# Order of the first loads, engine of the mixer's squares, and precedence of the last tile in a two-layer hybrid decoder trunk

**Profiler page.** One profiled execution on the slowest core, in us unless ns is written; L12 is line 12 of the kernel. 1 busy time (PEld: TensorE's weight loads), 2 busy tenths in 40 slices (PEclk: granted clock), 3 DMA queues, 4 the chain that ended last, 5 costly groups with the idle time before them and its releaser, 6 DMA issues.

```text
span 1597.4 us, 29940 instructions; the slowest of 8 cores (1593.8 to 1597.4 us)
## 1 busy us (share of the span) xinstructions
PE 1530.8 (96%) x9907; PEld 919.8 (58%) x9947; DVE 1183.6 (74%) x2232; ACT 787.4 (49%) x1563; POOL 496.7 (31%) x567
## 2 busy tenths in 40 slices
PE   3998999999799999999999999999999999999996
PEld 2655778778455555555555555555555555555553
DVE  1726767766898877787889765578977788888785
ACT  2525655555654444353467422345643444444676
POOL 3223444501722222221354400123421322222464
PEclk9999999999999999999999999999999999999998
DMA  9981000004350700700520240430410410700114
GB/s 169 180 157 37 2 2 2 2 1 57 56 88 1 119 1 1 103 17 1 73 35 1 34 73 1 66 54 1 67 35 1 65 35 1 119 1 1 43 43 127
DMA packets 52264, 74.81 MB, mean 47 GB/s; under 512 B 2064, under 2 KB 40336, under 8 KB 52112
## 3 DMA queue, kind: packets, MB, share of 16 engines
q0 software_dynamic: 38272, 55.66, 23.4%
q1 hardware_dynamic: 13840, 17.23, 4.0%
HBM read 120.16 MB, written 8.39 MB: 80 GB/s over the span
## 4 chain that ended last, share of the span: by engine, by line
PE 89%; DVE 4%; issue 2%; ACT 2%; DMA 2%; POOL 0%; DVEq 0%; ACTq 0%; POOLq 0%
PE B L335 88%; DVE CX L365 2%; DMA RA<-l_w_in 2%; ACT SC L351 1%; PE B L339 1%; DVE SC L355 1%; DVE SC L365 0%; DVE X L365 0%; DVE RA L355 0%; DVE X L355 0%; ACT L351 0%; ACT RA L351 0%; ACT B L351 0%; POOL SC L355 0%; DVE CX L360 0%
## 5 line engine op out<-in xcount | busy, mean ns | idle before, releaser
L335 PE MATMUL B<-CX,RA 128*128 128x413 bf16 (+3 forms) x5760 | 991.0, 325 | 17.7 <-DVE SC L365 7.2
L335 PEld LDWEIGHTS B<-CX,RA 128*128 128x128 bf16 x5760 | 560.3, 98 | 396.4 <-issue 27.5
L365 DVE SCALAR_TENSOR_TENSOR SC<-B,vecs,SC 128x411 f32<-128x411 f32 (+1 forms) x880 | 551.8, 643 | 78.5 <-ACT SC L351 40.7
L355 POOL TENSOR_TENSOR SC<-SC 128x411 bf16<-128x411 bf16 (+7 forms) x353 | 337.1, 958 | 680.8 <-ACT SC L351 385.3
L351 ACT ACTIVATE SC<-B,vecs 128x411 f32<-128x411 f32 (+2 forms) x448 | 308.6, 693 | 419.9 <-PE B L335 416.9
L335 PE MATMUL B<-SC,RA 128*128 128x411 bf16 (+3 forms) x2372 | 425.9, 327 | 1.1 <-DVE SC L355 1.1
L355 DVE TENSOR_TENSOR X<-X,B 128x411 f32<-128x411 f32 (+3 forms) x436 | 250.7, 582 | 107.3 <-PE B L335 104.3
L335 PEld LDWEIGHTS B<-SC,RA 128*128 128x128 bf16 x2372 | 229.8, 98 | 163.4 <-issue 1.3
L351 ACT ACTIVATE SC<-SC 128x411 bf16<-128x411 f32 (+8 forms) x484 | 195.2, 418 | 57.7 <-DVE SC L365 44.5
L351 ACT ACTIVATE SC<-B 128x512 bf16<-128x512 f32 (+8 forms) x128 | 67.1, 526 | 168.7 <-PE B L335 157.7
L351 ACT ACTIVATE SC<-X 128x411 bf16<-128x411 f32 (+6 forms) x152 | 87.1, 595 | 42.8 <-DVE X L355 28.2
(11 more groups left out here) (69 smaller groups left out, 721.7 us busy)
## 6 DMA issues: line engine op xcount, KB each, us to landing
RA<-l_w_up POOLq DMA_DIRECT2D x10, 1536.0 KB, 20.3
RA<-l_w_down POOLq DMA_DIRECT2D x5, 1536.0 KB, 31.9
X<-xm SPq DMA_DIRECT2D x7, 1024.0 KB, 14.8
RA<-l_w_in POOLq DMA_DIRECT2D x7, 1024.0 KB, 17.4
RA<-l_w_up POOLq DMA_DIRECT2D x4, 1280.0 KB, 17.8
y<-X SPq DMA_DIRECT2D x3, 1644.0 KB, 8.4
X<-xp POOLq DMA_DIRECT2D x8, 512.0 KB, 33.5
RA<-l_w_in POOLq DMA_DIRECT2D x2, 2048.0 KB, 72.2
```

The source lines that it names most:

```text
L335: P.add("pe", lambda e: e.matmul(out, lhsT=lhsT, rhs=rhs, start=start, stop=stop), reads, writes, cost=cost or max(0.026, free(out) / 2400.0))
L355: P.add(eng, lambda e: e.tensor_tensor(out=out, in0=in0, in1=in1, op=op), reads, writes, cost=cost)
L365: P.add("dve", lambda e: e.scalar_tensor_tensor(out=out, in0=in0, scalar=scalar, in1=in1, op0=op0, op1=op1), reads, writes, cost=0.16 + 0. ...
```

**Timings so far.**

| | before |
|---|---|
| time, median of 3 runs | 1597.83 us (1597.47 to 1598.69) |
| time of the profiled execution | 1598.9 us |
| span of its slowest core | 1597.4 us (cores 1593.8 to 1597.4) |
| TensorE busy | 1530.8 us (96%) |
| DVE busy | 1183.6 us (74%) |
| ACT busy | 787.4 us (49%) |
| GpSimd busy | 496.7 us (31%) |
| chain that ended last | TensorE 89%, DVE 4%, issue 2%, ACT 2%, DMA 2% |

**Computes.**

```python
def step(carry, xs):
    C, n, m = carry
    qb, kb, vb, li, lf = xs
    b = jnp.cumsum(lf, axis=-1)
    logD = b[..., :, None] - b[..., None, :] + li[..., None, :]
    logD = jnp.where(causal, logD, -jnp.inf)
    inter = b + m[..., None]
    m_t = jnp.maximum(inter, jnp.max(logD, axis=-1))
    Dm = jnp.exp(logD - m_t[..., None])
    sc = jnp.exp(inter - m_t)
    sk = jnp.einsum('bhtd,bhsd->bhts', qb, kb) * Dm
    num = jnp.einsum('bhts,bhsv->bhtv', sk, vb) + sc[..., None] * jnp.einsum('bhtd,bhdv->bhtv', qb, C)
    den = jnp.sum(sk, axis=-1) + sc * jnp.einsum('bhtd,bhd->bht', qb, n)
    hb = num / jnp.maximum(jnp.abs(den), jnp.exp(-m_t))[..., None]
    ...

def short_conv_mixer(x, w_in, conv_w, conv_b, w_out):
    ...
    y = causal_dwconv(cgate * xin, conv_w, conv_b)
    return (bgate * y) @ w_out

def conv_ffn(x, w_up, conv_w, conv_b, w_down):
    u = causal_dwconv(x @ w_up, conv_w, conv_b)
    gate = u[..., :D_FF]
    val = u[..., D_FF:]
    return (jax.nn.silu(gate) * val) @ w_down

    ...
    for i in range(DEPTH):
        mixer = mixers[i % N_MIXERS]
        x = x + mixer(rmsnorm(x, mix_norms[i]), *mix_params[i])
        x = x + conv_ffn(rmsnorm(x, ffn_norms[i]), *ffn_params[i])
    return rmsnorm(x, final_norm)
```

**Modification.** Loads: the identity and the gate weights come in one small float32 load (ini) and are cast by DVE; the vectors and constants are split into what is needed at once and the rest; the first tile of x is loaded by itself, then the key weights, then the second tile, and every later load waits until an earlier one has landed (the list of gates). A dummy Ln stands on ACT at the start. Mixer: from the third unit on, the squares of the norm are made by ACT and added by DVE. The early norms of tiles 1 and 2 of the first ConvFFN square on ACT and sum in PSUM on TensorE. Tail: the down projection, adds and norm of the last tile have precedence (boost), six PSUM banks serve its down projection, bank 3 its norm, GpSimd takes feature blocks 0, 2, 4 of the last scaling, and tiles 3 and 4 are stored in four pieces each. Renamed keys (vec2, cft, cbm, xk) only follow the split loads.

```diff
@@ -29,13 +29,14 @@
 XB = 413
 
 V_G = 0
-V_FC = 40
-V_SC = V_FC + 352
-V_HN = V_SC + 32
+V_HN = 40
 V_BG = V_HN + 8
 V_FLAG = V_BG + 8
 V_PM = V_FLAG + 1
-NV = V_PM + 1
+NVE = V_PM + 1
+V_FC = NVE
+V_SC = V_FC + 352
+NV = V_SC + 32
 
 
 class Instr:
...
@@ -459,7 +459,7 @@
         ZT = [odd[:, 512 * i:512 * (i + 1)] for i in range(8)]
         pjunk = [C_f[:, 512 * i:512 * (i + 1)].bitcast(BF16) for i in range(2)]
         kw_keys = ["pkw%d" % i for i in range(NPC)]
-        xt_keys = ["xt%d" % i for i in range(NPC // 2)]
+        xt_keys = ["xt%d" % i for i in range(NPC // 2)] + ["xt_low"]
         ZT_keys = ["ZT%d" % i for i in range(8)]
         for U in range(2):
             for vb in range(8):
@@ -474,9 +474,12 @@
             P.alias["Cf%d" % h] = ["pj%d" % (h // 2)]
 
 
-        def load_xt(m):
+        def load_xt(m, gate):
             out = X[:, m, XH:XW].bitcast(BF16).rearrange("p (c d) -> p c d", c=2)
-            DMA("pool", out, xp[256 * m:256 * (m + 1), :].rearrange("(c p) d -> p c d", p=128), [], ["xt%d" % m], "xt%d" % m)
+            DMA("pool", out, xp[256 * m:256 * (m + 1), :].rearrange("(c p) d -> p c d", p=128), [gate], ["xt%d" % m], "xt%d" % m)
+
+        def xk(i):
+            return "xt%d" % (i // 2) if i != NPC - 2 else "xt_low"
 
         units = [dict(c0=0, n=264, off=PAD, lcs=[0, 128, 256])]
         for k in range(7):
@@ -487,24 +490,35 @@
 
         def load_x(U):
             c0, n = units[U]["c0"], units[U]["n"]
-            DMA("sp", X[:, :, c0:c0 + n], xmv[:, :, c0:c0 + n], [] if U > 1 else ["xt%d" % (4 - 2 * U)], xkeys(c0, c0 + n), "xld%d" % U,
+            DMA("sp", X[:, :, c0:c0 + n], xmv[:, :, c0:c0 + n], [("xt2", "xt0", "w_v", "w_q")[U]] if U < 4 else [], xkeys(c0, c0 + n), "xld%d" % U,
                 after=xt_keys if c0 >= XH else ())
 
-        DMA("pool", cb[:], cb_d, [], ["cb"], "cb")
-        load_xt(7)
-        DMA("pool", Wg, w0v[:, :, 3072:3080], [], ["w_g"], "w_g")
-        for hf in range(2):
-            DMA("pool", Wqk[:, 4 * hf:4 * hf + 4, 512:1024], w0v[:, 4 * hf:4 * hf + 4, 512:1024], [], ["w_k%d" % hf], "w_k%d" % hf)
+        ini = odd[:, 3584:3968].bitcast(F32)
+        DMA("sp", ini, ini_d, [], ["ZT7"], "ini")
+        DMA("sp", vec[:, 0:NVE], vec_d[:, 0:NVE], [], ["vec"], "vec")
+        DMA("sp", cf[:, 128:384], cf_d[:, 128:384], [], ["cf"], "cf")
+        for i in (NPC - 1, NPC - 2):
+            if i == NPC - 2:
+                for hf in range(2):
+                    DMA("pool", Wqk[:, 4 * hf:4 * hf + 4, 512:1024], w0v[:, 4 * hf:4 * hf + 4, 512:1024], [], ["w_k%d" % hf], "w_k%d" % hf)
+            DMA("pool", xt[i], xp[128 * i:128 * (i + 1), :], [], [xk(i)], xk(i))
+        CP(cb[:, 0:128], ini[:, 0:128], ["ZT7"], ["cb"])
+        CP(Wg, k3(ini[:, 128:192], KC), ["ZT7"], ["w_g"])
+        gates = [xk(15), "w_k0", "w_k1", "xt_low", "xt6", "xt5", "xt4", "xt3", "xt2", "xt1", "xt0", "w_v", "w_q", "slot1a"]
         for m in range(6, -1, -1):
-            load_xt(m)
-        DMA("pool", Wv, w0v[:, :, 1024:2048], [], ["w_v"], "w_v")
-        DMA("pool", Wqk[:, :, 0:512], w0v[:, :, 0:512], [], ["w_q"], "w_q")
-        DMA("pool", Wo, w0v[:, :, 2048:3072], [], ["slot1a"], "slot1a")
-        DMA("pool", Wout, kview(w0_out), [], ["slot1b"], "slot1b")
+            load_xt(m, gates[6 - m])
+        DMA("sp", vec[:, NVE:NV], vec_d[:, NVE:NV], ["xt4"], ["vec2"], "vec2")
+        DMA("sp", cf[:, 0:128], cf_d[:, 0:128], ["xt4"], ["cft"], "cft")
+        DMA("pool", cb[:, 128:256], cb_d, [gates[6]], ["cbm"], "cbm")
+        DMA("pool", Wv, w0v[:, :, 1024:2048], [gates[7]], ["w_v"], "w_v")
+        DMA("pool", Wqk[:, :, 0:512], w0v[:, :, 0:512], [gates[9]], ["w_q"], "w_q")
+        DMA("pool", Wo, w0v[:, :, 2048:3072], [gates[10]], ["slot1a"], "slot1a")
+        DMA("pool", Wout, kview(w0_out), [gates[11]], ["slot1b"], "slot1b")
         load_x(0)
         load_x(1)
 
         MEMSET("dve", lacc, 0.0, ["lacc"])
+        ACT(dab[:, 0:1], lacc[:, 0:1], AF.Ln, ["lacc"], ["dab"], bias=1.0)
         MEMSET("pool", xn[0][:, :, 0:PAD], 0.0, ["xn0_%d" % kc for kc in range(KC)])
         MEMSET("pool", qT[0][:, :, 0:PAD], 0.0, ["qT0_%d" % h for h in range(4)])
         MEMSET("pool", kT[0][:, :, 0:PAD], 0.0, ["kT0_%d" % h for h in range(4)])
...
@@ -577,12 +591,20 @@
                 def f():
                     P.lbl = "normU_sq(%d)" % U
                     xin, xk, b2 = X[:, kc, c0:c0 + n], xkeys(c0, c0 + n, [kc]), kc % 2
+                    if U < 2:
+                        if kc == 0:
+                            TT(uacc[:, 0:n], xin, xin, ALU.mult, xk, ["uacc"], eng="pool")
+                            return
+                        TT(usq[b2][:, 0:n], xin, xin, ALU.mult, xk, ["usq%d" % b2], eng="pool")
+                        o, ok = (uacc, "uacc") if kc < KC - 1 else (usq[b2], "usq%d" % b2)
+                        TT(o[:, 0:n], uacc[:, 0:n], usq[b2][:, 0:n], ALU.add, ["uacc", "usq%d" % b2], [ok], eng="pool")
+                        return
                     if kc == 0:
-                        TT(uacc[:, 0:n], xin, xin, ALU.mult, xk, ["uacc"], eng="pool")
+                        ACT(uacc[:, 0:n], xin, AF.Square, xk, ["uacc"])
                         return
-                    TT(usq[b2][:, 0:n], xin, xin, ALU.mult, xk, ["usq%d" % b2], eng="pool")
+                    ACT(usq[b2][:, 0:n], xin, AF.Square, xk, ["usq%d" % b2])
                     o, ok = (uacc, "uacc") if kc < KC - 1 else (usq[b2], "usq%d" % b2)
-                    TT(o[:, 0:n], uacc[:, 0:n], usq[b2][:, 0:n], ALU.add, ["uacc", "usq%d" % b2], [ok], eng="pool")
+                    TT(o[:, 0:n], uacc[:, 0:n], usq[b2][:, 0:n], ALU.add, ["uacc", "usq%d" % b2], [ok])
                 return f
 
             def mm():
@@ -662,7 +684,7 @@
                 b = bl[gi]
                 pr = U % 2
                 c0 = units[U]["c0"]
-                bk = fbank() if U < NU - 1 else 4 + gi % 3
+                bk = fbank() if U < NU - 1 else (4, 5, 7)[gi % 3]
                 proj_mm(bk, Wout, 0, b, n, lambda kc: hs[pr][:, kc, off:off + n], ["slot1b"], "hs%d" % pr + "%.0s")
                 dst = X[:, b[0]:b[0] + len(b), c0:c0 + n]
                 xk = xkeys(c0, c0 + n, b)
@@ -690,7 +712,7 @@
             cp = c % 2
             sm = small[cp]
             A = sm["A"]
-            MM(banks[7][:, 264:268], tri, sm["l4"], True, True, ["cf", "l4%d" % cp], ["B7"])
+            MM(banks[7][:, 264:268], tri, sm["l4"], True, True, ["cft", "l4%d" % cp], ["B7"])
             MM(banks[7][:, 268:272], ones_f, sm["l4"], True, True, ["cf", "l4%d" % cp], ["B7"])
             TT(A[:, 0:4], sm["gl"][:, 0:4], banks[7][:, 264:268], ALU.add, ["gl%d" % cp, "B7"], ["A%d" % cp])
             TS(A[:, 4:8], banks[7][:, 264:268], -1.0, ALU.mult, ["B7"], ["A%d" % cp], s2=-LNS, op1=ALU.add)
...
@@ -880,7 +902,8 @@
         assert c == NCH
 
         XN = [k3(CX[:, k * KC * XB:(k + 1) * KC * XB], KC) for k in range(5)]
-        nx = dict(sq=None, rstd=None)
+        nx = dict(sq=None, rstd=None, db=0)
+        POOLK = (0, 2, 4)
 
         def norm_tile(k, gcol, xnkeys, final=False):
             a, b = TILES[k]
@@ -891,7 +914,7 @@
             n = b - a
             off = 0 if (k == 0 or final) else 2
             sq2, rst, acc = nx["sq"], nx["rstd"], nx["acc"]
-            tail = final and k == 4
+            tail = final and k == 4 or nx["pe"]
             last = KC - 1
             wide, wkey = (banks[nx["bank"]()], "B%d" % nx["bank"]()) if nx["act"] else (rst, "nrstd")
 
@@ -901,7 +924,7 @@
                     xin, xk = X[:, kc, a:b], xkeys(a, b, [kc])
                     b2 = kc % len(sq2)
                     o, ok = (acc, "nacc") if kc == 0 and not tail else (sq2[b2], "nsq%d" % b2)
-                    if nx["act"]:
+                    if nx["act"] or tail:
                         ACT(o[:, 0:n], xin, AF.Square, xk, [ok])
                     else:
                         TT(o[:, 0:n], xin, xin, ALU.mult, xk, [ok], eng="pool")
@@ -937,7 +960,7 @@
                 def f():
                     P.lbl = "normT_ap(%d)" % k
                     rk = xkeys(a, b, [kc])
-                    if final and kc % 3 == 1:
+                    if final and kc in POOLK:
                         TT(X[:, kc, a:b], X[:, kc, a:b], rst[:, 0:n], ALU.mult, rk + ["nrstd"], rk, eng="pool")
                         return
                     if final:
@@ -961,9 +984,9 @@
             post = [ap(kc) for kc in range(KC)]
             pre = [step(kc) for kc in range(KC)]
             if final:
-                for kc in (1, 4, 7):
+                for kc in POOLK:
                     pre.append(lambda kc=kc: scale(kc))
-                post = post[0:4] + [out(0, 4)] + post[4:6] + [out(4, 6)] + post[6:8] + [out(6, 8)] if tail else post + [out(0, 8)]
+                post = sum([post[q:q + 2] + [out(q, q + 2)] for q in range(0, KC, 2)], []) if k > 2 else post + [out(0, 8)]
             elif k > 0:
                 post.insert(0, halo)
```

(43 more changed lines are left out.)

**After the run.** Change in run time: -1.4%.

The kernel took 1575.55 us (median, 1575.36 to 1576.36) against 1597.65 us before; the ratio is 0.9862, with a 95% interval of 0.985 to 0.9875. In some executions of the experiments one die ran at a lower clock; they are left out of every time given here.

A forecast was written before the change was run, and what follows sets the result against it. The prediction took TensorE as the bound, busy for 1530.8 of 1597.4 us, so only its idle stretches could be won. Its terms, -9 +1 -3 -2, sum to -13 us, so 1585 us, range 1577 to 1593.

The forecast's parts named there:

- the mixer's term: Mixer: 18 us of added squares' additions on DVE and 48 squares on ACT have room, some delaying the recurrent chain: +1 us.
- The start: Kernel start: last key weights land at 14 to 16 us in place of 25.2, the stretch behind moves along: -9 us.
- The step to the ConvFFN: From 400 to 420 us, TensorE idle 8.3 us: sums of squares go from GpSimd to ACT and TensorE: -3 us.
- The end: After the down projection's last matmuls: with precedence the last tile's adds end about 2.5 us earlier, scalings fit the gap: -2 us.

**Why the prediction was right in direction and wrong in size.**

**The main cause.** The kernel gained 22.1 us (1597.65 to 1575.55), where 13 were forecast. Two parts make most of it. With the new first loads alone it gains 12.7 us (1584.68 against 1597.37 us): the last key weights land at 16.5 us where they landed at 25.2. With the mixer's squares moved from GpSimd to ACT and DVE alone it gains 4.5 us (1592.86 us). The other 4.9 us, by subtraction, belong to the early norms and the tail, and to what the parts do to each other.

| part of the span | forecast, us | slowest cores | medians of eight cores |
|---|---|---|---|
| start to first chunk | -9 | -11.5 | -9.4 |
| mixer, first to last chunk | +1 | -7.3 | -7.1 |
| last chunk to last matmul of the down projection | -3 | -2.3 | -3.3 |
| from there to the end | -2 | -1.4 | -2.1 |

Only the mixer's term is far off, and it is nearly all of the miss.

**The mixer, the step that failed.** The prediction charged +1 us for the squares: 18 us of new additions on DVE, of which some would delay the recurrence. It put at nothing what GpSimd's work had been doing to DVE. The stretch from the first to the last chunk fell by 7.3 us (274.1 to 266.8 us). The new additions did cost what was charged: 18.4 us of DVE (36 at 426 ns, the last one of each unit 511 ns). But while GpSimd squared the next unit, DVE scaled the current one, and each scaling took 751 ns in place of 503. 55 of them gave back some 13.6 us (55 x 248 ns), and the small steps of the recurrence itself, such as the four-column additions (232 to 161 ns), got shorter too, so that DVE's busy time in the stretch fell from 192.6 to 184.1 us.

What shows it is a pair of runs on the full change in which GpSimd does idle work, with the operations of TensorE, DVE and ACT in the same order. With 56.9 us of it beside the squares the kernel took 1575.68 us, as the full change, and the scaling 523 ns. With 54.8 us of the same work released together with the scaling it took 1583.54 and 1585.25 us, the scaling 716 ns, and the stretch was back at 274.3 us. So not the amount of GpSimd's work but its coinciding with DVE's scaling costs the 7.5 us. Nor is it DVE's busy time in total: this was 191.1 us in the run without cost and 191.9 us with the squares alone moved (a stretch of 269.4 us), close to the 192.6 us of before (274.1 us); where GpSimd's work lay beside the scalings it was 200.2 us. So what counts is which of DVE's operations are slow; how much of the 7.5 us is due to the larger sum of 200.2 us was not separated. The longer scalings reach TensorE through the recurrence's own steps on DVE: for these it waited 2.3 us in the stretch, in the full change and in the run without cost alike, and 5.4 us with the idle work beside the scalings (5.9 us before).

The hint stood in the trace of before, once shapes are kept apart: the scaling of 256 columns had a mean of 751 ns, the recurrence's update of 256 columns, by the same instruction but with one input in PSUM, 472 ns. The page alone is no guide here, since its groups mix shapes: it gives 778 against 421 ns before and still 591 against 423 after.

The Trainium skill, "SBUF — State Buffer", section "Who interferes with whom", has the rule that fits: a DVE instruction with two SBUF inputs contends with a GpSimd instruction that reads SBUF, because its second input comes through the read interface that both share. The trace agrees: the scaling has two SBUF inputs and changed (751 to 503 ns), the update with an input in PSUM did not (472 and 474 ns). The page also says that the one issued second is blocked until the first has finished; the runs show the times and not how the wait comes about: in the trace of before a scaling with GpSimd beside it took 805 ns on average, 329 more than one without, and GpSimd's operations of 256 columns 717 ns.

The rule for two SBUF inputs is not the whole of it: operations of DVE with a single tensor as input changed as well, a cast of four columns from 237 to 173 ns and a `tensor_scalar` of 256 columns from 420 to 378.

**The start.** Forecast -9 us, measured -11.5 us to the first chunk on the slowest cores and -9.4 by the medians of eight. The reasoning held: the key weights were put at 14 to 16 us and came at 16.5, and by 40 us TensorE's idle time was down from 24.5 to 14.8 us (-9.7). The norm of the first unit, whose sum had stood at 101.9 us in TensorE's queue, runs at 80.6 us, ahead of its use; putting it back behind the products of the earlier tiles with their keys cost 1 us or so of idle time (0.5 to 1.5 us; the kernel took 1577.67 us). With the loads alone the recurrence, too, was 2.2 us shorter (3.6 by the medians); why was not taken apart.

**The step to the ConvFFN.** Forecast -3 us; from the last chunk to the last matmul of the down projection the slowest cores gained 2.3 us (1180.1 to 1177.7 us), the median 3.3. TensorE's idle time in the 60 us behind the last chunk fell from 8.3 to 3.1 us; with the loads alone and with the squares alone it stayed at 8.3. So this gain belongs to the early norms and the new PSUM banks beside them, which were not tried apart. Up to the last matmul TensorE was idle for 5.2 us less but busy for 2.9 us more (1.4 by the medians), since the norms' sums are matmuls now.

**The end.** Forecast -2 us, and right by luck: it is the sum of a larger gain and a loss that the prediction left out. With the last tile ahead of tile 3 the last matmul is followed by the last scalings after 4.9 us, where it took 9.1: the adds end 0.7 us behind it in place of 3.8, and the wait for the inverse norm is filled with tile 3's scalings. (The prediction counts four of these between the adds of before; the trace has five.) But behind the last scalings 2.8 us were given back (8.35 to 11.1 us; 2.1 by the medians). Tile 3 is now scaled only behind the last tile's adds, from 1559.41 us, and its first store is issued 3.5 us ahead of the last scalings where it was issued 5.7 us ahead. The DMA rate of the last 23 us, in 40 slices, before and after:

```profile
GB/s 0 0 0 0 0 0 0 0 0 0 0 0 0 0 0 0 306 389 280 237 309 392 380 386 249 0 0 0 0 284 375 397 375 358 346 378 366 28 0 0
```

```profile
GB/s 0 0 0 0 0 0 0 0 0 0 0 0 0 0 0 63 343 243 154 154 229 177 197 189 323 315 314 282 313 216 273 307 380 380 375 326 210 82 3 0
```

Before, tile 3's store had landed when the last tile's began; now the stores of both, 3.3 MB, run without a gap to the end, and the last one lands 7.9 us after its issue where it took 5.1. The pieces were not to blame: with the large pieces this stretch took 13.6 us and the kernel 1577.48 us. That the joined stores cause the loss is read from the traces and was not tried.

**What is left open.** Single traces vary by a microsecond or two: the squares alone were 6.3 us ahead in the profiled spans of the slowest cores (1591.1 against 1597.4) and 4.5 us in the medians of the runs. What in the new loads gives the 12.7 us was not tried apart, nor what the early norms and the tail give each by itself in kernel time.

**What to carry to other kernels.**

Before counting work moved off GpSimd as a cost to DVE, compare the mean of DVE's operations with two SBUF inputs with that of equally wide ones that read PSUM, shape by shape: a gap between them (here 751 against 472 ns) is what the move can give back, though what it is worth in time depends on which operations hold others up. Look in the timeline at what the two engines do at the same moment, not at their busy shares: the same 55 us of GpSimd's work cost nothing at one moment and 8 us at another. Where all DMA engines are full from the start, order the loads by first use and hold the later ones back: nearly the same bytes, loaded so, gave 12.7 us here. Before a term is judged by the slowest core, look at the other cores of the trace.

**What the runs showed of the hardware.**

- Beside GpSimd's 256-column operations DVE's scaling with two SBUF inputs took 716 to 751 ns on average against 503 to 525 with few or none beside it, a float32 addition of four columns 232 against 161 ns, a cast of four columns 237 against 173, a `tensor_scalar` of 256 columns 420 against 378. Operations with an input in PSUM did not change (472 and 474 ns; 686 and 688 ns for 512 columns).
- GpSimd's own operations were slowed in the kernel before: a square of 256 columns took 730 ns beside a scaling and 609 without one, an addition 798 and 679. The idle multiplications were hardly slowed: their median was 612 ns both beside the squares and beside the scalings (means 654 and 637 ns).
- A 512 KB load of x landed a median of 33.5 us after its issue when all were issued at once, and 12.6 us when each waited for an earlier one, at much the same rate of the DMA engines (163 and 173 GB/s from 20 to 40 us).
